# Moving two weight loads of a two-layer trunk from the opening stage into the backward pass

### Which function is being tuned?

```python
for i in range(2):                                  # layer 0: GLA mixer, layer 1: RG-LRU mixer
    mod = silu(c) @ ada_w[i] + ada_b[i]             # ada_w[i]: 1024 x 3072
    sh, scl, gt = split(mod, 3)
    h = rms_norm(x, norm_pre[i]) * (1 + scl) + sh
    ...
    x = x + gt * rms_norm(y, norm_post[i])

# layer 0
q, k, v, g, lr_f, lr_b = split(h @ gla_w_in)        # g: the gate branch
o_f, s_f = gla_scan(q, k, v, log_gate(lr_f), s0_f)
o_b, s_b = gla_scan(flip(q), flip(k), flip(v), flip(log_gate(lr_b)), s0_b)
o = rms_norm(o_f + flip(o_b), norm_w)
y = (o * silu(g)) @ w_out
# layer 1: z, g = split(h @ lru_w_in); conv; gated linear recurrences both ways; y = ((h_f + h_b) * silu(g)) @ w_out
```

### Which lines change?

The loads of WOS and WGP leave the opening stage. In the backward pass GpSimd issues one 128-row piece of one of them for each block of tokens: blocks 1 to 8 one of WOS, now with room for one piece, blocks 9 to 16 one of WGP. VectorE scales a piece of WOUT behind the decay input of blocks 2 to 9. The transposed keys have one buffer in place of two, so that the first transpose of a block waits for the last state product of the block before. In the forward pass of layer 1 a wait for the load of ZC is added ahead of its use on VectorE.

```diff
     with ExitStack() as st:
         AW = [sb(st, "aw%d" % i, [8, 512]) for i in range(3)]
-        WOS = sb(st, "wos", [8, D])
...
-                pool.memset(MH, -0.5).then_inc(*wt_ok.tick("mh"))
-                for dc in range(8):
-                    r0 = slice(dc * 128, (dc + 1) * 128)
-                    pool.dma_start(out=WOS[:, dc, :], in_=gwout_d[r0, :]).then_inc(*wo_in.tick(dc))
-                for dc in range(8):
-                    r0 = slice(dc * 128, (dc + 1) * 128)
-                    pool.dma_start(out=WGP[:, dc, :], in_=gwin_d[r0, 2048:3072]).then_inc(*wg_in.tick(dc))
+                pool.memset(MH, -0.5).then_inc(*mh_ok.tick("mh"))
                 pool.wait_ge(*w_in.at("cm"))
-                pool.wait_ge(*wg_in.at(7))
...
-                            dve.wait_ge(*c_in.at("gn"))
-                            dve.wait_ge(*wo_in.at(7))
-                            for dc in range(8):
-                                dve.tensor_scalar(WOUT[:, dc, :], WOS[:, dc, :], GN[:, dc % 2:dc % 2 + 1], None, ALU.mult)
...
-    KK = [sb(LA, "kk%d" % i, [4, 4, 128], BF16) for i in range(2)]
+    KK = sb(LA, "kk", [4, 4, 128], BF16)
+    WOS = sb(LA, "wos", [D])
...
-                        if ci == nt - 1 and i >= 3:
-                            sp.wait_ge(*ps[6].at(("kv", kvs(i - 3)[-1])))
-                        sp.dma_start_transpose(out=KK[(i - 1) % 2][:, ci], in_=QK[(i - 1) % 2][:, ci, 3].rearrange("p a b -> p (a b)")
+                        if ci == nt - 1 and i >= 2:
+                            sp.wait_ge(*ps[6].at(("kv", kvs(i - 2)[-1])))
+                        sp.dma_start_transpose(out=KK[:, ci], in_=QK[(i - 1) % 2][:, ci, 3].rearrange("p a b -> p (a b)")
...
             for i in range(NBLK + 1):
+                if 1 <= i < 9:
+                    r0 = slice((i - 1) * 128, i * 128)
+                    if i > 1:
+                        pool.wait_ge(*wt_ok.at(("wout", i - 2)))
+                    pool.dma_start(out=WOS, in_=gwout_d[r0, :]).then_inc(*wo_in.tick(i - 1))
+                elif 9 <= i < 17:
+                    r0 = slice((i - 9) * 128, (i - 8) * 128)
+                    pool.dma_start(out=WGP[:, i - 9, :], in_=gwin_d[r0, 2048:3072]).then_inc(*wg_in.tick(i - 9))
...
+            pool.wait_ge(*wg_in.at(7))
...
                 dve.tensor_scalar(LR[:, 0:nti(i) * 128], bank(4)[:, 0:nti(i) * 128], GROW[:, 2:3], None, ALU.add
                                   ).then_inc(*lr_ok.tick(i))
+                if 2 <= i < 10:
+                    dve.wait_ge(*wo_in.at(i - 2))
+                    dve.tensor_scalar(WOUT[:, i - 2, :], WOS, GN[:, i % 2:i % 2 + 1], None, ALU.mult
+                                      ).then_inc(*wt_ok.tick(("wout", i - 2)))
                 scan(i, 0)
...
                         dve.wait_ge(*t_ok.at(("n", u, "t")))
+                        dve.wait_ge(*zl_in.at(("n", u)))
```

More of the change, by code:

```diff
@@ L151, in _build @@
     GROW = sb(LA, "grow", [3])
+    GN = sb(LA, "gn", [2])
     w_in = sig("w_in", 1, 16)
+    wo_in = sig("wo_in", 1, 16)
+    wg_in = sig("wg_in", 1, 16)
+    wt_ok = sig("w_ready")
     c_in = sig("const_in", 8, 16)
@@ L157, in _build @@
         AW = [sb(st, "aw%d" % i, [8, 512]) for i in range(3)]
-        WOS = sb(st, "wos", [8, D])
-        GN = sb(st, "gn", [2])
         WG32 = sb(st, "wg32", [2, 128])
@@ L164, in _build @@
         aw_in = sig("aw_in", 3, 16)
-        wo_in = sig("wo_in", 1, 16)
-        wg_in = sig("wg_in", 1, 16)
         gp_st = sig("gpr_store", 2, 16)
@@ L169, in _build @@
         row_ok = sig("row_ready")
-        wt_ok = sig("w_ready")
+        mh_ok = sig("mh_ready")
         mod_ok0 = sig("modt_ready")
@@ L447, in state @@
                 for hd in range(4):
-                    mm = pe.matmul(PS[:, 3072 + hd * 256:3328 + hd * 256], KK[i % 2][:, ci, hd, :],
+                    mm = pe.matmul(PS[:, 3072 + hd * 256:3328 + hd * 256], KK[:, ci, hd, :],
                                    VV[i % 2][:, ci, hd * 256:(hd + 1) * 256], start=True, stop=True)
```

### What did one profiled run look like?

One profiled execution on the slowest core, in us unless ns is written; L12 is line 12 of the kernel. 1 busy time (PEld: TensorE's weight loads), 2 busy tenths in 40 slices (PEclk: granted clock), 3 DMA queues, 4 the chain that ended last, 5 costly groups with the idle time before them and its releaser, 6 DMA issues. The chain is left out here.

```text
span 3200.1 us, 42967 instructions; the slowest of 8 cores (3151.5 to 3200.1 us)
## 1 busy us (share of the span) xinstructions
PE 2380.4 (74%) x11064; PEld 1060.0 (33%) x11064; DVE 2165.5 (68%) x2795; ACT 1768.8 (55%) x2960; POOL 1127.1 (35%) x1140
## 2 busy tenths in 40 slices
PE   4757877787776868999995867779999961465655
PEld 0123333333333434555553323234444420122222
DVE  0136667767674547667674688777778784799996
ACT  0034654565443535666662666667667673977771
POOL 2001211221122435555553334332322232255656
PEclk8879999999988889999997989899999985677777
DMA  9745766666649999999994100011444436556764
GB/s 244 213 132 160 202 194 182 203 203 195 187 136 255 208 220 285 282 278 291 284 257 110 42 21 20 14 30 58 149 166 152 152 142 160 178 188 228 224 200 161
DMA packets 477318, 560.40 MB, mean 175 GB/s; under 512 B 301068, under 2 KB 311564, under 8 KB 477076
## 3 DMA queue, kind: packets, MB, share of 16 engines
q1 hardware_dynamic: 463000, 535.90, 58.2%
q0 software_dynamic: 14080, 21.76, 4.1%
HBM read 303.77 MB, written 202.26 MB: 158 GB/s over the span
## 5 line engine op out<-in xcount | busy, mean ns | idle before, releaser
L905 PE MATMUL ps<-wout,ogt 128*128 128x512 bf16 x1056 | 266.0, 398 | 81.1 <-DVE ty L1016 42.4
L419 POOL TENSOR_TENSOR sbt<-sf,elb 128x1024 bf16<-128x1024 f32 x65 | 123.8, 1905 | 555.9 <-DVE sf L601 481.9
L1199 PE MATMUL ps<-hl,win 128*128 128x512 bf16 (+1 forms) x1360 | 317.5, 379 | 1.6 <-DVE hl L1339 1.6
L1590 PE MATMUL ps<-wo,hg 128*128 128x512 bf16 x640 | 184.1, 448 | 138.6 <-DVE hg L1692 81.7
L1161 POOL CAST zc<-zc 128x1024 bf16<-128x1024 f32 (+1 forms) x85 | 98.6, 1160 | 524.8 <-DVE zc L1378 493.7
L484 PE MATMUL ps<-ht,wq 128*128 128x512 bf16 (+1 forms) x1088 | 240.7, 378 | 49.8 <-DVE qk L659 49.8
L1231 PE MATMUL ps<-zh,diag 128*128 128x512 bf16 (+1 forms) x680 | 181.4, 416 | 126.3 <-POOL zh L1167 113.5
L525 ACT CAST vv<-ps 128x1024 bf16<-128x1024 f32 x66 | 66.6, 1010 | 363.4 <-PE ps L472 363.4
L472 PE MATMUL ps<-wq,ht 128*128 128x512 bf16 x1056 | 263.2, 406 | 1.0 <-DVE qk L659 1.0
L620 DVE TENSOR_TENSOR_SCAN cb<-cm,eb 128x1024 f32<-128x1024 bf16 (+1 forms) x72 | 160.7, 2236 | 152.3 <-ACT eb L536 152.3
L867 PE MATMUL ps<-wgp,lh 128*128 128x512 bf16 x1056 | 242.9, 384 | 18.5 <-DMA lh<-h_s 18.5
(11 more groups left out here) (153 smaller groups left out, 5470.3 us busy)
## 6 DMA issues: line engine op xcount, KB each, us to landing
lqk<-qk_s SPq DMA_DIRECT2D x66, 512.0 KB, 5.9
xt<-x SPq DMA_DIRECT2D x64, 512.0 KB, 5.2
qk_s<-qk SPq DMA_DIRECT2D x16, 2048.0 KB, 7.7
lx<-x SPq DMA_DIRECT2D x64, 512.0 KB, 7.1
aw<-ada_w SPq DMA_DIRECT2D x12, 2048.0 KB, 18.1
zc_s<-zc SPq DMA_DIRECT2D x40, 512.0 KB, 2.8
hb_s<-hb SPq DMA_DIRECT2D x40, 512.0 KB, 2.6
zcf<-zc_s SPq DMA_DIRECT2D x40, 512.0 KB, 5.4
```

The lines of the kernel that those rows point to most:

```text
L419: pool.tensor_tensor(SBT[m % 2], SF, ELB[:, :, kid(m):kid(m) + 1].broadcast_to([128, 4, 256]), ALU.mult).then_inc(*sb_ok.tick(m))
L905: m = pe.matmul(bank(2 + hf), OGT[j % 2][:, vc, :], WOUT[:, vc, hf * 512:(hf + 1) * 512], start=vc == 0, stop=vc == 7)
L1199: m = pe.matmul(bank(e)[:, 0:N], WIN[:, dc, ct * 128:(ct + 1) * 128], hview(i)[:, dc, :], start=dc == 0, stop=dc == 7)
L1590: m = pe.matmul(bank(b0 + hf), HG[i % 2][:, ct, tt * 128:(tt + 1) * 128], WO[:, ct, hf * 512:(hf + 1) * 512], start=ct == 0, stop=ct == NC ...
```

### How long did it take before?

| | us |
|---|---|
| Measured, median of 3 runs | 3214.97 (3204.93 to 3386.08) |
| Profiled execution, its own time | 3201.81 |
| Its span on the slowest core (all cores 3151.5 to 3200.1) | 3200.1 |
| PE busy | 2380.4 (74%) |
| DVE busy | 2165.5 (68%) |
| ACT busy | 1768.8 (55%) |
| POOL busy | 1127.1 (35%) |

### What did the forecast say?

The prediction took the DMA engines to limit the opening, then TensorE once the loads left. It summed 3215 - 19 (opening) + 2 (contention with transposes) to about 3198 us, range 3180 to 3215 us.

### What happened to the run time?

Change in run time: -0.6%.

The kernel after the change takes 3195.14 us in the median of 20 runs, against 3216.14 us before, also in 20 runs. The ratio is 0.994, with a 95% interval of 0.9916 to 0.9964: 19 us faster, give or take 8 us. The program runs in one of two states, and the ratio compares runs of the faster one alone, while the medians also hold the slow runs, 7 before and 4 after. The profiled execution's slowest core has a span of 3181.3 us (all cores 3144.2 to 3181.3), against 3200.1 us.

What follows compares the result with a forecast made beforehand.

Steps and rivals of the forecast that it cites:

- The moved loads hold up layer 0's ada_w blocks: Opening: the moved loads, 6.3 MB, take some 30 us of engine time; without them the sixth block could land near 75 us.
- TensorE becomes the limit, so that only 19 us come: Opening: without the loads TensorE limits, three blocks at 7.0 to 8.8 us end near 88 to 90 us; 19 us off.
- The scaling leaves the opening and gives nothing: Opening: the 5.4 us of WOUT scaling fall where TensorE waits for ada_w anyway, so removing them gains nothing.
- The backward pass takes the loads back for about 2 us: Backward pass: 6.3 MB return in 16 blocks; scaling, 0.67 us each, is free; contention with transposes may cost 2 us.
- The single key buffer is free: Backward pass: the new wait for the previous block's last state product is met before the queries and keys awaited anyway.
- The wait added in layer 1's forward pass is already met: Forward LRU pass: the added wait should already be met; no cost was put on it.

### Why was the prediction right, and where its terms were off?

The prediction said 3198 us and the kernel took 3195.14 us, against 3216.14 us before. The cause is the opening stage: it ends 24.0 us earlier, at 146.7 in place of 170.7 us in the mean of the cores, because the loads of the output product's and the gate branch's weights no longer share the DMA engines with the ada_w blocks (twelve of 2 MB, six for each layer) that TensorE waits for.

- *The moved loads hold up layer 0's ada_w blocks.* Right. Before, the sixth block's matmuls began at 101.9 us behind a wait for data; after, blocks four to six run back to back from 65.1 to 85.9 us. The software queue's share of 170 us fell from 32.7% to 17.8%, 25 us of engine time (I had put it at some 30 us), and 24.0 us came out. With only the gate branch's weights moved the opening was 11.1 us shorter. With both loads kept in the opening but held until the sixth block was done, layer 0 ended at 86.8 us, and then TensorE waited 22.5 and 7.4 us for the next two blocks, which were issued at the same time, and the stage took 172.9 us. The Trainium skill, page "Trainium Kernel Development and Optimization", Key Constraints, says that transfers issued from SyncE's, ScalarE's and GpSimd's queues run on the same 16 engines and interleave; these runs agree: layer 0's blocks, from SyncE's queue, end at 85.9 us without those loads of GpSimd's queue and at 110.3 us with them.

- *TensorE becomes the limit, so that only 19 us come.* For layer 0's blocks the mechanism was right and the term mis-sized: 24.0 us. I let blocks four to six end near 88 to 90 us, at 7.0 to 8.8 us each, and took the larger end of that range from blocks that had paused for data. Running without a pause they took 6.9 us each. The clock goes the same way. Of the following rows the first is the kernel before, the second the one after (us; busy times of PE, PEld, DVE, ACT and POOL; granted clock; DMA share; GB/s):

```profile
60.00:80.00 20.00, 12.17 (x25) 2.11 (x24) 0.68 (x1) 0.00 (x0) 0.00 (x0) 0.83 1.01 305
```

```profile
60.00:80.00 20.00, 18.90 (x45) 3.59 (x44) 2.05 (x4) 0.00 (x0) 0.00 (x0) 1.00 0.72 226
```

  Before, TensorE paused for data between blocks and was granted 0.83 of its 2.4 GHz; after, it worked 18.9 of 20 us and was granted 1.00. I had also read one core only, and the one with the shortest opening of the eight, 167.7 us against the mean of 170.7 us; on it layer 0's blocks ended at 109.0 us, against 110.3 us in the mean. TensorE is not the limit of all the rest: 9.5 us of waiting for layer 1's first block remain, because SyncE issues it only once layer 0's last block is done, while the DMA engines stand at 0.19 for the 14 us before.

- *The scaling leaves the opening and gives nothing.* Right. With the scaling left at its place and half of the loads gone, it ran from 101.3 us for 5.4 us and ended before the next ada_w block came at 109.1 us.

- *The backward pass takes the loads back for about 2 us.* It is 1.8 us longer, and with as many weight loads again in that stage 3.1 us more, in a stage whose length differs by 20 us from core to core. VectorE's total wait for the transposed activations stayed at 46 us in all three. The scaling took 0.74 us, not the 0.67 us of before, inside an idle time that ScalarE ends. That the whole is small is shown; its exact size is not.

- *The single key buffer is free.* Right: with it and the wait added in layer 1 alone, the loads left where they were, the backward pass took 801.1 us against 803.2 us.

- *The wait added in layer 1's forward pass is already met.* It is met, and I took that to mean that it costs nothing. That step failed: the last stage takes 2.3 us more. In its place the profile shows one more wait instruction of 21 ns ahead of a product on VectorE, 45 times. The gap ahead of that product grows from 0.12 to 0.18 us, or from 5.4 to 8.2 us in all, on an engine that is busy 96 of the 100 us from 2800 us on the slowest core. With this wait and the key buffer alone, the loads not moved, the last stage was lengthened just so, 499.5 against 497.2 us.

The sum over opening, backward pass, layer 0's forward pass, layer 1 up to its forward pass, and that pass is -24.0 + 1.8 - 1.4 + 1.6 + 2.3 = -19.7 us. The terms of -1.4 and +1.6 us belong to stages whose code is unchanged and are not explained; layer 0's forward pass alone, unchanged in every kernel run here, took from 741.2 to 746.2 us in the mean of the cores. The 5 us more in the opening and the 2.3 us of the wait partly cancel, which is why 3198 us came so near: that part is luck.

### What carries over to other kernels?

Where a stage waits for its transfers, other bytes loaded beside them cost their DMA time: here 6.3 MB cost 24 us in the opening, and about 2 us, not told from scatter, in a stage whose wait for transfers did not grow. Holding them until a later point of the same stage gave nothing, as they then met the next transfers that were waited for; look for a stretch in which the DMA engines are idle first. When a stage turns from waiting on data to computing without pause, size the compute at the rate of uninterrupted work, not at that of blocks that paused. Ask of an added wait not only whether it is met, but how often it stands on the engine that ends the stage, and compare its gaps with those of before, also where they are too short for the profile to list.

### What did the runs show of the hardware?

- One more semaphore wait on VectorE whose data had always landed, behind one that stood there before, widened the gap ahead of the product from 0.12 to 0.18 us (from 5.4 to 8.2 us in 45), and the stage grew by 2.3 us.
- The cores of one execution can be granted different clocks for the same work. With the loads held behind the sixth block, two cores waited 22.5 us alike for the seventh block; one then did five blocks without pause in 36.6 us, the other in 44.0 us. Their granted clocks at that time:

```profile
140.00:160.00 20.00, 20.00 (x48) 3.96 (x47) 8.02 (x12) 0.00 (x0) 0.00 (x0) 1.00 0.62 208
```

```profile
140.00:160.00 20.00, 20.00 (x39) 3.64 (x38) 1.36 (x2) 0.00 (x0) 0.00 (x0) 0.81 0.81 257
```

  Both were busy for the whole 20 us, one at 1.00 and one at 0.81 of 2.4 GHz. The pause did not bring this about, as the same two cores differed ahead of it:

```profile
60.00:80.00 20.00, 18.21 (x43) 3.36 (x41) 2.71 (x4) 0.00 (x0) 0.00 (x0) 1.00 0.71 229
```

```profile
60.00:80.00 20.00, 18.62 (x37) 3.33 (x36) 1.36 (x2) 0.00 (x0) 0.00 (x0) 0.81 0.69 217
```

  The second core and one other stood so. Their openings took 183.0 and 181.4 us, those of the other six cores 164.8 to 174.3 us, against 142.1 to 151.2 us after the change. Why these two were granted less is open.
